# ScalarE takes the copies and squares of the first input; one-column products are spread behind units of matmuls; the norm ahead of a panel alternates chunks and low parts

## The edit

1. At the start ScalarE copies `xT` out of PSUM and takes the squares from the same bank. TensorE adds the squares up over chunks and partitions in eight accumulating matmuls with ones, in bank 2, in place of eight additions on GpSimd and one such matmul later. The products of block 0 begin when its own sums are complete.
2. The products of blocks 2 to 4 are made inside the stick-breaking attention, eight at a time ahead of the scores of heads 3, 5 and 7; those of block 5 one by one behind the eight units of the down projection that follows; those of blocks 6 to 11 two by two behind the 24 units of the first layer's three ffn down projections. TensorE's code of these four stages is unrolled.
3. In the first layer's ffn stages the last two units have no loads and sums of `ada_w`; the others have more.
4. In the norm ahead of the second layer's first panel, VectorE makes low parts of two chunks between scaled chunks, in place of all eight scaled chunks and then all low parts.

```diff
         gemm_stage("down", 8, DC, a["ev_w_out"][0], "y", gate=16)
         steps[-1][1].after_stick = True
+        steps[-1][1].products = (0, [3])
+        steps.append(("mods", 1))
         ffn(0)
-        steps.append(("mods", 1))
+        downs = [st for k, st in steps if k == "gemm" and st.kind == "down" and st.rhs == "mid"]
+        for part, st in enumerate(downs):
+            st.products = (1, [2 * part, 2 * part + 1])
+        steps.append(("mods", 2))
 
         norm_step(lambda c: NA[:, 2 * DC + c:2 * DC + c + 1], lambda c: MOD[:, 48 + c:49 + c])
+        current_norm[0].for_panel = True
...
-            return range(16 * part + 16 * l // st.n, 16 * part + 16 * (l + 1) // st.n)
+            n = st.n - 2
+            return range(16 * part + 16 * min(l, n) // n, 16 * part + 16 * min(l + 1, n) // n)
...
-            for c in range(DC):
-                pool.wait_ge(n_sq, past(c + 1))
-                pool.wait_ge(n_add, past(1 + c))
-                pool.tensor_tensor(sq_sum, sq_sum, squares[c % 2], ALU.add).then_inc(n_add, 1)
...
                     mm.then_inc(gemm, 1)
+                    if st.products:
+                        n = len(st.products[1])
+                        products(*st.products, first=n * (u - st.base), n=n)
...
-                if fresh and not norm_list[ni].raw:
+                if fresh and si > 1 and not norm_list[ni].raw:
                     pe.wait_ge(n_add, past((DC + 1) * si))
                     pe.matmul(bank[2], ones, sq_sum, start=True, stop=True).then_inc(n_ss, 1)
...
+            def first_square(c):
+
+                pe.wait_ge(n_sq, past(c + 1))
+                mm = pe.matmul(bank[2], ones, squares[c % 2], start=c == 0, stop=c == DC - 1)
+                mm.then_inc(n_add if c < DC - 1 else n_ss, 1)
...
-            pe.wait_ge(s_first, 2 * DC)
+            def products(part, blocks, first=0, n=None):
+
+                q = ada_parts[part]
+                for i in range(first, first + (n or DC * len(blocks))):
+                    b, t = blocks[i // DC], i % DC
+                    if t == 0 or i == first:
+                        pe.wait_ge(s_acc, past(q["before"] + DC * (b + 1)))
+                    c = q["blocks"][b] * DC + t
+                    mm = pe.matmul(sum_column(c), q["sums"][b][:, t * P:(t + 1) * P], ones[:, 0:1], start=True, stop=True)
+                    if t == DC - 1:
+                        mm.then_inc(s_red, 1)
+
             for b in range(FIRST):
+                pe.wait_ge(s_first, 2 * DC - 1 + b)
                 add_up(first_sum[b], b)
-
-            def mods(part):
-                q = ada_parts[part]
-                if part == 0:
-                    pe.wait_ge(stk["output_low"], past(8))
-                pe.wait_ge(s_acc, past(q["before"] + DC * len(q["blocks"])))
-                for b, block in enumerate(q["blocks"]):
-                    add_up(q["sums"][b], block)
...
+                        if kt == 2 and par and i:
+                            products(0, [i - 1])
...
             for c in range(DC):
-                act.wait_ge(s_xc, c + 1)
-                act.wait_ge(n_add, past(c))
-                act.activation(squares[c % 2], ch(xT, c), ACT.Square).then_inc(n_sq, 1)
+                act.wait_ge(s_xt, c + 1)
+                act.activation(ch(xT, c), bank[5 + c % 2], ACT.Copy).then_inc(s_xc, 1)
+                act.wait_ge(n_add, past(c + 1))
+                act.activation(squares[c % 2], bank[5 + c % 2], ACT.Square).then_inc(n_sq, 1)
...
             for k in range(DC):
-                dve.wait_ge(s_xt, k + 1)
-                dve.tensor_copy(ch(xT, k), bank[5 + k % 2]).then_inc(s_xc, 1)
                 dve.wait_ge(s_adaw[k % 4], 16 * (k // 4 + 1))
...
                 if part == 0:
-                    modulation(FIRST, 6, [(0, 1)])
+                    modulation(FIRST, 5, [(0, 1)])
+                elif part == 1:
+                    modulation(5, 6, [])
...
                 for c in range(DC):
+                    if c > 1 and c % 2 and norm_list[ni].for_panel:
+                        norm_low(dve, n_lod, ni, c - 3, shift)
+                        norm_low(dve, n_lod, ni, c - 2, shift)
```

More of the change, by code:

```diff
@@ L98, in __init__ @@
         self.next_kc = None
+        self.products = None
         self.after_stick = False
@@ L302, in __init__ @@
                 self.before = DC * sum(not n.raw for n in norm_list)
+                self.for_panel = False
                 norm_list.append(self)
@@ L444, in program, with par_bank, sum_column @@
         n_par = [sum(load[0] == t for load in par_loads) for t in range(PT_TILES + 1)]
+        def par_bank(t):
+            return bank[(0, 1, 3)[t]][:, 0:P]
         FIRST = 2
+        def sum_column(c, n=1):
+            t, o = (bank[6], 2 * P) if FIRST * DC <= c < 5 * DC else (bank[7], 0)
+            return t[:, o + c:o + c + n]
         first_sum = [zt(14, 2), zt(34, 2)]
@@ L878, in _, with run_units @@
                         split(st, i, 1)
-        def run_units(eng, st, do):
+        def run_units(eng, st, do, unroll=False):
             b, n = st.base, st.n
@@ L888, in run_units @@
             do(unit(0, 0), None)
-            if st.raw_next:
+            if st.raw_next or unroll:
                 for l in range(1, n):
@@ L1017, in do @@
                         pe.matmul(bank[2], ones, sq_sum, start=True, stop=True).then_inc(n_ss, 1)
-                run_units(pe, st, do)
+                run_units(pe, st, do, unroll=st.products is not None)
             def ready(st, first, part, k):
@@ L1051, in _ @@
             pe.wait_ge(s_x, 16)
+            def first_square(c):
+                pe.wait_ge(n_sq, past(c + 1))
+                mm = pe.matmul(bank[2], ones, squares[c % 2], start=c == 0, stop=c == DC - 1)
+                mm.then_inc(n_add if c < DC - 1 else n_ss, 1)
+            pe.wait_ge(n_add, past(2))
             for c in range(DC):
@@ L1054, in _ @@
                     pe.wait_ge(s_xc, c - 1)
+                    pe.wait_ge(n_sq, past(c - 1))
                 for b in range(NB):
@@ L1057, in _ @@
                 mm.then_inc(s_xt, 1)
+                if c:
+                    first_square(c - 1)
+            first_square(DC - 1)
             for t in range(PT_TILES):
                 pe.wait_ge(s_par[t], 16 * n_par[t])
-                pe.transpose(bank[t][:, 0:P], tmp[t][:, 0:P], ident).then_inc(s_pt, 1)
+                pe.transpose(par_bank(t), tmp[t][:, 0:P], ident).then_inc(s_pt, 1)
             def add_up(sums, block):
@@ L1065, in add_up @@
                     c = block * DC + t
-                    mm = pe.matmul(bank[7][:, c:c + 1], sums[:, t * P:(t + 1) * P], ones[:, 0:1], start=True, stop=True)
+                    mm = pe.matmul(sum_column(c), sums[:, t * P:(t + 1) * P], ones[:, 0:1], start=True, stop=True)
                 mm.then_inc(s_red, 1)
-            pe.wait_ge(s_first, 2 * DC)
+            def products(part, blocks, first=0, n=None):
[8 more added lines that the diff above has]
+                        mm.then_inc(s_red, 1)
             for b in range(FIRST):
+                pe.wait_ge(s_first, 2 * DC - 1 + b)
                 add_up(first_sum[b], b)
-            def mods(part):
-                q = ada_parts[part]
-                if part == 0:
-                    pe.wait_ge(stk["output_low"], past(8))
-                pe.wait_ge(s_acc, past(q["before"] + DC * len(q["blocks"])))
-                for b, block in enumerate(q["blocks"]):
-                    add_up(q["sums"][b], block)
             def lru():
@@ L1414, in _ @@
                 elif kind == "mods":
-                    mods(st)
+                    continue
                 elif kind == "stick":
@@ L2040, in _ @@
             dve.memset(eps, EPS)
-            dve.memset(sq_sum, 0.0).then_inc(n_add, 1)
-            dve.memset(pad[:, 0:3], 0.0)
+            dve.memset(ones, 1.0).then_inc(n_add, 1)
+            dve.memset(pad[:, 0:3], 0.0).then_inc(n_add, 1)
             dve.memset(TMP[:, :].rearrange("p (t n) -> p t n", n=S)[:, 0:PT_TILES, 0:P], 0.0).then_inc(s_zero, 1)
             dve.memset(Z[:, 32 * S:34 * S], 0.0).then_inc(s_zgate, 1)
-            dve.memset(ones, 1.0)
             dve.wait_ge(s_ini, 1)
             for k in range(DC):
-                dve.wait_ge(s_xt, k + 1)
-                dve.tensor_copy(ch(xT, k), bank[5 + k % 2]).then_inc(s_xc, 1)
                 dve.wait_ge(s_adaw[k % 4], 16 * (k // 4 + 1))
@@ L2061, in _ @@
                 dve.wait_ge(s_pt, t + 1)
-                dve.tensor_copy(PV[:, t * P:(t + 1) * P], bank[t][:, 0:P]).then_inc(s_ptc, 1)
+                dve.tensor_copy(PV[:, t * P:(t + 1) * P], par_bank(t)).then_inc(s_ptc, 1)
             dve.wait_ge(s_const, 16)
@@ L2093, in modulation @@
                 c = slice(b0 * DC, b1 * DC)
-                link(dve.tensor_tensor(MOD[:, c], bank[7][:, c], col("ada_b", b0 * DC, (b1 - b0) * DC), ALU.add))
```

(3 more changed lines are left out.)

## The program it belongs to

```python
def adaln_params(c, w, b):
    m = jax.nn.silu(c) @ w + b
    return [t[:, None, :] for t in jnp.split(m, 6, axis=-1)]

def first_block(x, c, ada_w, ada_b, ...):
    for layer in range(DEPTH):                       # DEPTH = 2
        sh1, sc1, g1, sh2, sc2, g2 = adaln_params(c, ada_w[layer], ada_b[layer])
        h = rms_norm(x, norm_mix_g[layer]) * (1.0 + sc1) + sh1
        if layer % 2 == 0:
            ...                                      # recurrence and stick-breaking attention
            mix = jnp.concatenate([ya, yb], axis=-1) @ ev_w_out[e]
        else:
            ...                                      # window attention
        x = x + g1 * mix
        h = rms_norm(x, norm_ffn_g[layer]) * (1.0 + sc2) + sh2
        x = x + g2 * conv_ffn(h, ...)
    return x
```

## The kernel as it stood

| | us |
|---|---|
| median of 3 runs | 3102.44 (3097.84 to 3103.82) |
| profiled execution, its own time | 3103.11 |
| profiled execution, span | 3101.3 |
| TensorE matmuls busy | 2920.3 (94%) |
| TensorE weight loads busy (beside matmuls) | 2384.2 (77%) |
| VectorE busy | 1723.4 (56%) |
| ScalarE busy | 1222.7 (39%) |
| GpSimd busy | 1102.3 (36%) |
| mean granted clock of TensorE | 0.968 of full speed |

### Profiler output for the unedited kernel

The page is one execution under the profiler, slowest core; times in us unless marked ns, Lnnn a source line. Parts: engine busy times, 40 slices in busy tenths (PEclk is TensorE's granted clock), DMA queues, the critical chain, the costliest instruction groups (busy, mean ns, idle before and its releaser), DMA issues. The chain is left out here.

```text
span 3101.3 us, 40139 instructions
## 1 busy us (share of the span) xinstructions
PE 2920.3 (94%) x13768; PEld 2384.2 (77%) x13768; DVE 1723.4 (56%) x2186; ACT 1222.7 (39%) x2059; POOL 1102.3 (36%) x483
## 2 busy tenths in 40 slices
PE   5989999998899999999889999999899999999999
PEld 3767778877677888887568888888787887788887
DVE  7575767474556463765854333575375726563333
ACT  2564432223554322343542222465445653332221
POOL 3411444443224444444224444444203440144443
PEclk7999999998999999999999999999899999999999
DMA  5244445452112333332013333223102320033332
GB/s 196 84 139 137 145 135 190 142 159 69 38 35 81 97 98 96 91 92 79 8 48 95 95 95 95 90 90 94 37 1 69 90 82 8 21 95 95 95 95 95
DMA packets 364858, 278.85 MB, mean 90 GB/s; under 512 B 13362, under 2 KB 320947, under 8 KB 363699
## 3 DMA queue, kind: packets, MB, share of 16 engines
q1 hardware_dynamic: 363472, 276.76, 29.1%
q10 hardware_dynamic: 1251, 0.33, 0.0%
HBM read 274.96 MB, written 2.10 MB: 89 GB/s over the span
## 5 line engine op out<-in xcount | busy, mean ns | idle before, releaser
L828 POOL TENSOR_TENSOR w_lo<-w_raw,w_hi 128x1024 fp32r<-128x1024 f32 (+1 forms) x424 | 1045.4, 2466 | 1811.9 <-ACT w_hi L1508 1810.9
L1508 ACT ACTIVATE w_hi<-w_raw 128x1024 fp32r<-128x1024 f32 (+1 forms) x424 | 445.6, 1051 | 1129.3 <-PE banks L1012 828.1
L960 PE MATMUL banks<-w_hi,h_hi 128*128 128x512 f32 x960 | 387.5, 404 | 10.5 <-ACT h_hi L1685 7.2
L963 PE MATMUL banks<-w_hi,h_lo 128*128 128x512 f32 x960 | 378.7, 394 | 3.7 <-DVE h_lo L511 3.7
L966 PE MATMUL banks<-w_lo,h_hi 128*128 128x512 f32 x960 | 379.4, 395 | 0.7 <-POOL w_lo L828 0.7
L1003 PE MATMUL banks<-h_hi,w_hi 128*128 128x512 f32 x1280 | 340.3, 394 | 10.0 <-ACT h_hi L1692 9.8
L1008 PE MATMUL banks<-h_lo,w_hi 128*128 128x512 f32 x1280 | 319.3, 390 | 1.6 <-DVE h_lo L511 1.5
L1003 PEld LDWEIGHTS banks<-h_hi,w_hi 128*128 128x128 f32 x1280 | 242.6, 190 | 66.1 <-issue 14.5
L1012 PE MATMUL banks<-h_hi,w_lo 128*128 128x512 f32 x1152 | 284.6, 389 | 0.0
L1008 PEld LDWEIGHTS banks<-h_lo,w_hi 128*128 128x128 f32 x1280 | 240.3, 188 | 55.0 <-DVE h_lo L511 5.5
L1012 PEld LDWEIGHTS banks<-h_hi,w_lo 128*128 128x128 f32 x1152 | 216.3, 188 | 44.9
(11 more groups left out here) (317 smaller groups left out, 4487.2 us busy)
## 6 DMA issues: line engine op xcount, KB each, us to landing
w_raw<-in_m_w_up SPq DMA_DIRECT2D x64, 512.0 KB, 3.9
w_raw<-in_m_w_down SPq DMA_DIRECT2D x64, 512.0 KB, 3.4
Z<-in_ada_w SPq DMA_DIRECT2D x48, 512.0 KB, 4.8
w_raw<-in_kv_w SPq DMA_DIRECT2D x48, 512.0 KB, 3.7
w_raw<-in_ffn_w_gate SPq DMA_DIRECT2D x44, 512.0 KB, 3.8
w_raw<-in_ffn_w_up SPq DMA_DIRECT2D x44, 512.0 KB, 3.8
tmp<-in_ada_w SPq DMA_DIRECT2D x32, 512.0 KB, 4.6
w_raw<-in_ffn_w_down SPq DMA_DIRECT2D x32, 512.0 KB, 3.4
```

What stands on the lines that cost most here:

```text
L828: pool.tensor_tensor(wlo[j][:, 0:n], raw[j][:, 0:n], whi[j][:, 0:n], ALU.subtract).then_inc(s_wlo, 1)
L960: pe.matmul(t, hh, wh, start=k == 0, stop=False)
L963: pe.matmul(t, hl, wh, start=False, stop=False)
L1508: act.activation(whi[par][:, 0:kc * P], raw[par][:, 0:kc * P], ACT.Copy).then_inc(s_whi, 1)
```

## On the chip

About level: a run takes 0.42% less time than it did.

The changed kernel took 3088.49 us (median of 6 runs, 3086.05 to 3090.25) against 3102.18 us for the kernel before on the same chip: a ratio of 0.9958 with a 95% interval of 0.9947 to 0.997, or 13.7 us less. The profiled execution has a span of 3088.5 us against 3101.3 us.

The account below looks back on a forecast made before the run. TensorE was taken to bound the kernel nearly throughout, except at three places where it waits or works at a low clock. The terms 6.3 + 6.5 + 3.5 = 16.3 us gave 3086 us, range 3075 to 3095.

Parts of the forecast that it names:

- a faster start: At the kernel's start: fewer VectorE copies, the squares' matmul made earlier, some overlap of block 0's products; 6.3 us gained.
- products moved out of a gap behind the stick-breaking attention: Behind that attention: 11.65 us of products leave the path, less their price elsewhere, plus a quicker projection start; net 6.5 us.
- out of a gap ahead of the second layer: Ahead of the second layer: 15.44 us of products leave, 96 records cost 10.6 us in the down projections; net 3.5 us.
- VectorE's copies: At the start: each copy delays the next pair of sums by 0.60 us; six of eight count, about 3.6 us gained.
- an earlier matmul of 2.04 us: At the start: the matmul of the squares' sum, 2.04 us between the bar and ScalarE's log, is made earlier.
- Making 24 products inside the attention: In the stick-breaking attention, where TensorE is busy: 48 records moved there cost 5.3 us.
- The price of a record: For moved products at TensorE's high clock: a record costs about 0.11 us.
- the projection, following at once, would save 2 us at the full clock: Down projection behind the stick-breaking attention: its first eight matmuls, 3.75 us at about half clock, take some 2 us less.
- block 5's products: Moved into the down projection behind the stick-breaking attention: their 16 records cost 1.8 us.
- The lighter last units: Last units of the ffn stages made lighter: a gain under 1 us, not in the sum.
- The forecast's way to a slower kernel: Moved products cost 0.3 us a record, some 48 us against 33 us of stalls; about 3112 us; chance of slower 0.03.
- The alternating low parts: Second layer's panel: begins about 3.3 us earlier, but TensorE should wait for the second weights' high part; counted as nothing.

## Review

### Why the prediction was right in direction and size, and where its parts were off

The forecast was 3086 us from three terms, a faster start (6.3 us), products moved out of a gap behind the stick-breaking attention (6.5 us net) and out of a gap ahead of the second layer (3.5 us net). The kernel took 3088.49 us, 13.7 us less than before. That the total came so close is in part luck: the start brought nearly twice its term, and 9.5 us of losses that the forecast did not have, or had smaller, took it back.

**The main cause of the gain is the start, and it was undersized.** The first norm's first scaled chunk came 11.5 us earlier (54.25 to 42.75 us). The forecast counted 3.6 us of VectorE's copies, an earlier matmul of 2.04 us and some overlap. It missed that GpSimd's additions of squares were slowing VectorE's sums (its multiply-adds of `ada_w`): all fourteen take about 1.28 us in the changed kernel, 17.9 us together, and before they took up to 2.29 us, with a median of 1.98 us, 25.3 us together. From the first to the last of them it took 27.9 us before and 19.1 us after. The copies that left freed less than their 3.6 us, because waits of 1.3 us in all, 0.8 us of them for a load, came in their place. The earlier matmul gave 2.2 us, as forecast (from the addition behind block 0's and 1's products to the first scaled chunk it took 4.2 us before and 2.0 us after). One pair of before shows the slowing in its timeline:

```profile
23.45 3.47 DVE L2057 SCALAR_TENSOR_TENSOR Z<-Z,small 128x1024 f32<-128x1024 f32 x2
...
24.28 1.57 POOL L821 TENSOR_TENSOR tmp<-tmp 128x512 f32<-128x512 f32 x1 [2.43 <-ACT tmp L1476]
```

The first sum of the pair had started when GpSimd's addition began and took 1.27 us. The second started at 24.65 us, when 1.2 us of the addition were left, and took 2.28 us, 1.0 us more. With the start's changes alone the kernel took 3092.44 us, 9.2 us less than before. With GpSimd's additions put back beside TensorE's, and the waits that order them, the fourteen sums took 25.3 us from the first to the last and not 19.1 us, so the additions alone account for 6.2 us of the 8.8 us by which this chain had become shorter. The first scaled chunk moved to 49.16 us, 6.4 us later, and the kernel took 3092.82 us. The Trainium skill, in "SBUF — State Buffer", section "Who interferes with whom", says that a VectorE instruction with two SBUF inputs contends with a GpSimd instruction that reads SBUF, and that the later one to issue blocks until the first has finished. These traces agree: a sum has two SBUF tensors as inputs, and 1.28 us became 2.28 us. VectorE's copies that stood between the sums read PSUM and kept their 0.68 us, also the one at 18.45 us that fell inside an addition.

**The gap behind the attention went as forecast; what failed there was the clock.** From the last low part to the first matmul of the projection the wait shrank by 11.7 us (12.98 to 1.27 us; forecast 11.65). Making 24 products inside the attention cost 6.7 us (its first scores to its last low part: 79.6 us before, 86.3 us after; forecast 5.3 us). The price of a record was right: in the kernel with GpSimd's additions put back, which has the same attention, TensorE's granted clock stayed at full speed from 193.0 us to the end of the attention, and the stretch took 84.8 us, 5.2 us more than before. In the changed kernel the clock fell to 0.50 right behind the first group of products (205.83 to 207.75 us):

```profile
208.20:211.60 3.40, 3.40 (x13) 2.48 (x13) 3.23 (x4) 3.10 (x7) 0.00 (x0) 0.50 0.22 57
```

The two other kernels with this attention had one such stretch and 86.5 us, and two such stretches and 88.0 us, so each is worth about 1.6 us. The two kernels without products there took 79.6 us each and had none. Four single profiles do not show what decides how many come. The other step that failed was that the projection, following at once, would save 2 us at the full clock: the granted clock fell to half behind its first matmuls, the first eight took 1.1 us less, and the next eight gave that back but for 0.2 us (2.67 + 3.02 us against 3.75 + 2.12 us). With block 5's products, 1.7 us where 1.8 us were forecast, the lead shrank by 1.0 us from the first matmul of the projection to the next norm, where the forecast had a gain of 0.2 us. Net: 11.7 - 6.7 - 1.0 = 4.0 us, where 6.5 us were forecast.

**The gap ahead of the second layer was right.** It shrank by 13.2 us (19.71 to 6.48 us from the last update of `xT` to the first scaled chunk). In the whole ffn part the lead shrank by 9.8 us: the products cost 0.25 us each behind a unit (seven units 41.38 us against 37.84 us), 0.03 us over the forecast, and the three stretches from one projection to the next gave back 1.3 us (111.05 to 109.80, 93.84 to 94.37, 74.06 to 73.43 us). The lighter last units lie in these stretches; no run changes them alone. Net 3.4 us, forecast 3.5 us. With these products back behind the last projection the kernel took 3093.4 us, 4.9 us more than the changed kernel. So 15.4 us of products removed from a gap are worth some 4 us, because they are only moved. The forecast's way to a slower kernel, 0.3 us a record, did not come about: at 0.25 us a product of two records, a record costs 0.125 us. Its sum was also off: 48 us of cost against 33 us of stalls would give 3117 us and not 3112 us.

**The alternating low parts were counted as nothing and cost 3.0 us.** The forecast named the mechanism: the panel starts earlier, but ScalarE reaches the second weights later, so TensorE waits. It left out what a wait does to the clock. Relative to the norm's first scaled chunk, the second matmul of the first unit started 3.3 us earlier than before, and the unit ended 3.4 us earlier. Then TensorE stood 1.3 and 1.7 us for the second weights' high and low parts; it was busy for 0.96 us of the 4 us from 724 to 728 us. The granted clock fell to 0.50 once more, and the following dozen matmuls started 0.43 us apart in place of 0.23 us. Without the alternation the stretch from this norm to the next took 218.69 us, with it 221.74 us, before 218.66 us. The kernel without it took 3087.46 us, 1.0 us less than the changed one, which does not stand out from the scatter of the runs.

**About 4 us went in the differential attention, which the change does not touch.** From its first scores to the first matmul behind it took 115.3 us before and 119.5 us in the changed kernel. Eight matmuls with values near the end of the stage took 2.40 us before and 3.89 us after, and the last head's ran at a mean clock of 0.66 and then 1.00 before, and at half clock after; the first two windows are of before, the other two of the changed kernel:

```profile
1575.00:1580.00 5.00, 4.24 (x9) 2.21 (x9) 0.69 (x1) 1.16 (x3) 0.00 (x0) 0.66 0.00 0
1580.00:1585.00 5.00, 2.02 (x10) 1.35 (x10) 0.75 (x1) 2.04 (x4) 0.00 (x0) 1.00 0.00 0
```

```profile
1560.00:1565.00 5.00, 4.63 (x8) 2.52 (x9) 0.69 (x1) 0.80 (x2) 0.00 (x0) 0.50 0.00 0
1565.00:1570.00 5.00, 4.23 (x13) 2.61 (x11) 0.00 (x0) 0.64 (x2) 0.00 (x0) 0.50 0.00 0
```

The four kernels of the experiments took 116.3, 116.9, 119.3 and 119.4 us for this same code. There is one profile of each, so whether it is chance or follows from when the stage begins stays open. The two that began it at 1459.0 us took 116.3 and 116.9 us, and the two that began it at 1453.6 and 1454.0 us took 119.3 and 119.5 us, which speaks for the second without showing it.

The terms as measured, in the profiled executions: 12.3 + 4.0 + 3.4 - 3.1 - 4.2 + 0.4 = 12.8 us, where 12.3 is the lead at the first scores of the stick-breaking attention and 0.4 the remainder to the end of the span. The start, the products ahead of the second layer and the alternation were each changed alone in an experiment; the 4.0 us and the 4.2 us rest on landmarks.

### What to carry to other kernels

Before you price a chain on one engine, look at what its neighbours do beside it: the same instruction with two durations in one trace (1.28 and 2.28 us here) can be a conflict, which putting the neighbour's work back alone shows, and taking the neighbour's work away can be worth more than the work taken off the chain itself. Work moved from a gap into stages where the same engine is busy saves only the difference between the gap and its price there: 13.2 us against 9.8 us here. An earlier start that runs into a wait can cost more than it brought: here a unit ended 3.4 us earlier, and the stage 3.0 us later, as TensorE's granted clock fell to half behind the wait. A gain read from single profiles of stages with such falls carries a few microseconds of uncertainty.

### What the runs showed of the hardware that was not expected

- One-column products in sequence did not keep TensorE's granted clock up. Before, it was 1.00 from 714 to 717 us and 0.50 from 720 to 729 us; TensorE had almost nothing but such products and was busy throughout. In the kernel with the products of blocks 6 to 11 last, it was 0.50 from 703 to 706 us with TensorE busy for 3.00 of 3.00 us.

```profile
720.00:729.00 9.00, 9.00 (x44) 9.00 (x44) 0.00 (x0) 0.00 (x0) 0.00 (x0) 0.50 0.00 0
```

- A one-column float32 product behind a full unit costs 0.25 us, two records of a 128x128 weight load each, and one product or two behind a unit cost the same apiece.
- A VectorE multiply-add of 128x1024 with two SBUF inputs took 1.28 us alone and up to 2.30 us beside a GpSimd addition of 128x512.
- Which of the two starts first decides. A VectorE instruction of the same kind, on only 128x1 elements, took 2.30 us in the changed kernel, where GpSimd's subtraction had begun 0.05 us before it, and 0.16 us in the kernel with the additions put back, where it began 0.01 us ahead of GpSimd's. The first two lines are of the changed kernel. VectorE's next work there began at 40.75 us, 0.6 us after the products it needed, so about half a microsecond of this conflict still stood on the path of the start.

```profile
38.36 2.34 POOL L841 TENSOR_TENSOR w_lo<-w_raw,w_hi 128x1024 fp32r<-128x1024 f32 x1 [37.89 <-ACT w_hi L1543]
38.41 2.30 DVE L2120 SCALAR_TENSOR_TENSOR small<-small 128x1 f32<-128x1 f32 x1
...
45.14 0.16 DVE L2131 SCALAR_TENSOR_TENSOR small<-small 128x1 f32<-128x1 f32 x1
45.15 2.36 POOL L848 TENSOR_TENSOR w_lo<-w_raw,w_hi 128x1024 fp32r<-128x1024 f32 x1 [11.66 <-ACT w_hi L1553]
```

- Stretches of half clock came and went in the same code: 115.3 to 119.5 us for the differential attention, which no kernel changed, and 84.8 to 88.0 us for the stick-breaking attention with products. A difference of 3 to 4 us between single profiles of this kernel can be that alone.
